# A two-layer encoder on eight cores: the last down projection with unsplit float32 weights in two column tiles

## The chip, the cores and the metric

One Trainium2 chip, all 8 cores of it (two dies of four). The 512 tokens are cut into eight chunks of 64, and each core computes the 64 output rows of one chunk, with as many earlier tokens as it needs; the cores exchange nothing. The metric is the device time of the slowest core in microseconds. Lower is better.

## The reference

The change lies in the second layer's feed-forward block and touches nothing ahead of it but the queues that feed it. Cut to that:

```python
def conv_ffn(h, w_up, conv_w, conv_b, w_down):
    T = h.shape[1]
    u = h @ w_up                                   # 1024 -> 2 * 2816
    up = jnp.pad(u, ((0, 0), (CONV_WIDTH - 1, 0), (0, 0)))
    c = conv_b + sum(up[:, i:i + T] * conv_w[i] for i in range(CONV_WIDTH))
    g, val = jnp.split(c, 2, axis=-1)
    return (jax.nn.gelu(g) * val) @ w_down         # 2816 -> 1024

x = x + conv_ffn(rms_norm(x, norm_ffn[1]), ...)
return rms_norm(x, norm_final)
```

Everything is float32. `w_down` of this layer is 2816 x 1024: 22 row blocks of 128 rows, 512 KB each.

## The kernel before

It is a hand-ordered program: each engine has its own instruction stream, and semaphores tie them together.

**Weights.** All weights come from HBM in 196 units of up to 128 x 1024 float32, loaded in a fixed order by one queue (SyncE, line 557) into a ring of raw buffers `w_raw` (13 of them from `U_X` on). The last 66 units are the second layer's up projection, `U_UP1` to `U_UP1 + 43`, in 11 groups of 4, and its down projection, `U_DN1` to `U_DN1 + 21`, one unit for each row block. A matmul of float32 values is done as three (or, here, four) faster ones on rounded parts: ScalarE copies a unit rounded into `w_hi` (`hi(u)`, line 643), VectorE writes the rest, `w_raw - w_hi`, into `w_lo` (`lo(u)`, line 952), and TensorE multiplies by both. There are 8 buffers of each (`AHEAD`), so that the split of a unit may run 8 split units ahead of TensorE. The units in the list `WHOLE` are not split: TensorE multiplies their raw float32 values. Before, these are two units of the first layer and the fourth unit of each of the up projection's groups 2 to 10.

**When a raw buffer is free.** The load of unit u goes into the buffer of unit u - 13. If that unit is split, SyncE waits for its `lo` (`w_lo_ready`); if it is in `WHOLE`, for TensorE to be done with it (`unit_done`).

**The up projection** (`moving_unit`, lines 1294 to 1296 and, for whole units, 1532). TensorE runs group i into one bank; ScalarE takes it out as `u_tok` (`u_evac`, line 878), TensorE transposes it (`turn_group`, line 1649), ScalarE and VectorE do the convolution in `cv1` (lines 886 and 1239), ScalarE the gelu of the gates (892) and VectorE the product (1245). Each group gives two row blocks of the down projection's left operand.

**The down projection** (line 1673). `y1[:, k, :]` is 128 wide: columns 0 to 63 hold the rounded product (ScalarE, line 896), columns 64 to 127 the rest of it (VectorE, line 1250), for the 64 tokens. With it as the stationary operand, `w_hi` and `w_lo` are streamed past it, 512 columns at a time, into two banks `B_FIN` and `B_FIN + 1`, so output rows 0 to 63 take the high part's share and rows 64 to 127 the low part's. Both banks start with the residual `x3`, put into rows 0 to 63 by a float32 matmul with `own_rows` (line 1666; its columns 64 to 127 are zero). `turn_group(10)` is put in after row block 1. Behind the last block the two halves of the rows are added (ScalarE copies rows 64 to 127 into `low_sum`, line 925; VectorE adds, 1277), squared and summed (928), the root and its inverse are taken (932, 1281), and the scaled result (1284) is written out.

**Order of the splits.** In both feed-forward phases of this layer ScalarE and VectorE go through the same iterations i = 0 to 12: units 4i + 8 to 4i + 11 from `U_UP1` on are split (`hi_later`, `lo_later`), with the group work between them. What is left of the splits stands behind that loop.

Of the kernel before, what the change touches and what calls it, by code (L numbers as in the profile page):

```python
# [22 lines left out]
F32 = mybir.dt.float32  # L23
F32R = mybir.dt.float32r
ACT = mybir.ActivationFunctionType
ALU = mybir.AluOpType
# [3 lines left out]
P = 128  # L30
# [4 lines left out]
CHUNK = 64  # L35
# [7 lines left out]
FC = DFF // P  # L43
# [26 lines left out]
U_UP0 = U_OUT0 + KC  # L70
# [3 lines left out]
U_UP1 = U_OUT1 + KC  # L74
U_DN1 = U_UP1 + UP
U_END = U_DN1 + FC
# [3 lines left out]
AHEAD = SPL + SPLX  # L80
# [8 lines left out]
GT = T // P  # L89
NG = UP // GT  # L90
WHOLE_KC = KC // GT
WHOLE_PAIRS = (0,)
WHOLE = [U_UP0 + 2 * i + k for i in WHOLE_PAIRS for k in range(2)] + [U_UP1 + GT * i + GT - 1 for i in range(2, NG)]


SEQ0 = """
# [42 lines left out]
def raw_slot(u):  # L139
    return u % RAW0 if u < U_X else (RAW0 + u - U_X) % RAW  # L140


def splits_to(u):

    return sum(v not in WHOLE for v in range(u + 1))


def split_slot(u):
    return u % SPL if u < U_S else (SPL + splits_to(u) - 1 - U_S) % AHEAD
# [8 lines left out]
def loads_to(u):  # L158

    return sum(raw_slot(v) == raw_slot(u) for v in range(u + 1))  # L160
# [32 lines left out]
def trunk(nc, xT, w_mix0, w_mix1, w_up, w_up1, w_down0, small, wg2, bias, w_down1, gain_row, out):  # L193
    ctx = ExitStack()
    with ctx:
        def sb(name, shape, dt=F32, where=ctx):
            return where.enter_context(nc.sbuf_tensor(name, shape, dt))

        def sem(name):
            return ctx.enter_context(nc.semaphore(name))  # L200
# [17 lines left out]
        w_raw = [sb(f"w_raw{r}", [P, UC]) for r in range(RAW0)]  # L218
        w_hi = [sb(f"w_hi{s}", [P, UC], F32R) for s in range(SPL)]
        w_lo = [sb(f"w_lo{s}", [P, UC], F32R) for s in range(SPL)]  # L220
# [52 lines left out]
        h_whole = sb("h_whole", [P, WHOLE_KC, WIN2])  # L273
        u_tok = [sb(f"u_tok{k}", [WIN2, T]) for k in range(2)]
        cv1 = [sb(f"cv1{k}", [P, GT, CHUNK]) for k in range(2)]
        y1 = sb("y1", [P, FC, 2 * CHUNK], F32R)
        sums = sb("sums", [WIN2, 4])
        base = sb("base", [WIN2, 2])
        rms = sb("rms", [WIN2, 2])
# [25 lines left out]
        ps = ctx.enter_context(nc.psum_tensor("ps", [P, 8, T], F32))  # L305
# [21 lines left out]
        B_FIN = 0  # L327


        w_loaded = [sem(f"w_loaded{r}") for r in range(RAW)]  # L330
        w_hi_ready = sem("w_hi_ready")
        w_lo_ready = sem("w_lo_ready")
        unit_done = sem("unit_done")
# [107 lines left out]
        tap2 = sem("tap2")  # L441
        gelu1 = sem("gelu1")
        mul1 = sem("mul1")
        y1_hi = sem("y1_hi")
        y1_lo = sem("y1_lo")
        fin_done = sem("fin_done")
        low_copied = sem("low_copied")
        fin_ready = sem("fin_ready")
# [29 lines left out]
        def half(n):  # L478
            return slice(n * T, (n + 1) * T)

        def group_unit(i):

            return U_UP1 + GT * i
# [139 lines left out]
        def _(act):  # L623
            s = nc.scalar

            def hi(u):

                if u in WHOLE:
                    return
                cols = down0_cols(u)  # L630
                if u == 0:
                    act.wait_ge(first_loaded, 16)
                    s.activation(w_hi[0][:, 0:T], w_raw[0][:, 0:T], ACT.Copy).then_inc(first_hi, 1)
                    act.wait_ge(w_loaded[0], 16)
                    s.activation(w_hi[0][:, T:UC], w_raw[0][:, T:UC], ACT.Copy).then_inc(w_hi_ready, 1)
                    return
                act.wait_ge(w_loaded[raw_slot(u)], 16 * loads_to(u))
                before = held_before(split_slot, u, SPLIT)
                if before is not None:
                    act.wait_ge(unit_done, before + 1)  # L640
                if u == U_S:
                    mixer_done(act)
                s.activation(w_hi[split_slot(u)][:, 0:cols], w_raw[raw_slot(u)][:, 0:cols], ACT.Copy).then_inc(w_hi_ready, 1)  # L643
# [29 lines left out]
            for step in SEQ0:  # L673
                name, i = step_of(step)
# [9 lines left out]
                elif name == "be":  # L684
                    n = MIX0[i][0]
# [132 lines left out]
            for step in SEQ1:  # L818
                name, i = step_of(step)
# [15 lines left out]
                elif name == "exp":  # L835
# [3 lines left out]
                    for n in range(tiles.start, tiles.stop):  # L839
                        ins = s.activation(pr[:, n, :], sc[:, n, :], ACT.Exp, bias=nm[:, n:n + 1], accum_out=rs[:, n:n + 1])  # L840
                    ins.then_inc(c_exp, 1)
                elif name == "tc":
                    act.wait_ge(c_t, i + 1)
                    ins = s.activation(prT[:, 4 * i:4 * i + 4, :].rearrange("p n k -> p (n k)"), ps[:, B_T[i], :], ACT.Copy)
                    if i == 1:
                        ins = s.activation(prT[:, NT - 1, :], ps[:, B_TX, P:2 * P], ACT.Copy)
# [34 lines left out]
            def mid_group(i):  # L881
                act.wait_ge(u_turned, i + 1)
                if i >= 2:
                    act.wait_ge(y1_lo, i - 1)
                for k in range(GT):
                    s.activation(cv1[i % 2][:, k, :], ut_ps(i, k)[:, HALO:WIN2], ACT.Identity,
                                 bias=tap(1, GT * i + k, 3), scale=tap(1, GT * i + k, 2)).then_inc(mid1, 1)
# [3 lines left out]
                gates = cv1[i % 2][:, 0:GT:2, :]  # L891
                s.activation(gates, gates, ACT.Gelu_apprx_tanh).then_inc(gelu1, 1)

            def y1_hi_part(i):
                act.wait_ge(mul1, i + 1)
                s.activation(y1[:, 2 * i:2 * i + 2, 0:CHUNK], cv1[i % 2][:, 1:GT:2, :], ACT.Copy).then_inc(y1_hi, 1)

            def hi_later(u):
                if u < U_END:
                    hi(u)  # L900

            for i in range(NG + 2):
                first = group_unit(i) + AHEAD
                if 1 <= i <= NG:
                    u_evac(i - 1)
                hi_later(first)
                if i >= 3:
                    y1_hi_part(i - 3)
                hi_later(first + 1)
                if i >= 2:  # L910
                    gelu_group(i - 2)
                hi_later(first + 2)
                hi_later(first + 3)
                if 1 <= i <= NG:
                    mid_group(i - 1)
            y1_hi_part(NG - 1)
            for u in range(group_unit(NG + 2) + AHEAD, U_END):
                hi(u)


            s.activation(warm[:, :], eps_col[:, :], ACT.Sqrt)
            for n in range(2):
# [14 lines left out]
        def _(dve):  # L937
            v = nc.vector

            def lo(u):  # L940

                if u in WHOLE:
                    return
                cols = down0_cols(u)
                if u == 0:
                    for cols, high, low in ((slice(0, T), first_hi, first_lo), (slice(T, UC), w_hi_ready, w_lo_ready)):
                        dve.wait_ge(high, 1)
                        v.tensor_tensor(w_lo[0][:, cols], w_raw[0][:, cols], w_hi[0][:, cols].bitcast(F32),
                                        ALU.subtract).then_inc(low, 1)
                    return  # L950
                dve.wait_ge(w_hi_ready, splits_to(u))
                v.tensor_tensor(w_lo[split_slot(u)][:, 0:cols], w_raw[raw_slot(u)][:, 0:cols],  # L952
                                w_hi[split_slot(u)][:, 0:cols].bitcast(F32), ALU.subtract).then_inc(w_lo_ready, 1)
# [288 lines left out]
            def product_group(i):  # L1242
                dve.wait_ge(gelu1, i + 1)
                gates, values = cv1[i % 2][:, 0:GT:2, :], cv1[i % 2][:, 1:GT:2, :]
                v.tensor_tensor(values, values, gates, ALU.mult).then_inc(mul1, 1)

            def y1_lo_part(i):
                dve.wait_ge(y1_hi, i + 1)
                two = slice(2 * i, 2 * i + 2)
                v.tensor_tensor(y1[:, two, CHUNK:2 * CHUNK], cv1[i % 2][:, 1:GT:2, :], y1[:, two, 0:CHUNK].bitcast(F32),  # L1250
                                ALU.subtract).then_inc(y1_lo, 1)

            def lo_later(u):
                if u < U_END:
                    lo(u)

            for i in range(NG + 2):
                first = group_unit(i) + AHEAD
                if i >= 2:
                    conv_group(i - 2)  # L1260
                lo_later(first)
                lo_later(first + 1)
                if i >= 3:
                    y1_lo_part(i - 3)
                lo_later(first + 2)
                if i >= 2:
                    product_group(i - 2)
                lo_later(first + 3)
            y1_lo_part(NG - 1)
            for u in range(group_unit(NG + 2) + AHEAD, U_END):  # L1270
                lo(u)


            dve.wait_ge(gain_loaded, 16)
            for n in range(2):
# [13 lines left out]
        def _(pe):  # L1289
# [374 lines left out]

            for n in range(2):
                mm(ps[:, B_FIN + n, :], own_rows[:, :], x3[:, half(n)], start=True, stop=False, skip_group_check=True)
            for k in range(FC):
                u = U_DN1 + k
                pe.wait_ge(w_lo_ready, splits_to(u))
                pe.wait_ge(y1_lo, k // 2 + 1)  # L1670
                for n in range(2):
                    for part in (w_hi, w_lo):
                        ins = mm(ps[:, B_FIN + n, :], y1[:, k, :], part[split_slot(u)][:, half(n)], start=False, stop=k == FC - 1,
                                 skip_group_check=True)
                    if k == FC - 1:
                        ins.then_inc(fin_done, 1)
                if k < FC - 1:
                    ins.then_inc(unit_done, 1)
                if k == 1:
                    turn_group(NG - 1)  # L1680


# [119 lines left out]
```

## Time and profile before

| | us |
|---|---|
| time of the kernel, median of three runs | 517.88 (516.84 to 518.12) |
| span of the profiled execution, slowest core (core 1) | 512.8 |
| spans of the eight cores in it | 505.2 to 512.8 |
| median time less that span | 5.1 |
| busy: TensorE / VectorE / ScalarE | 480.9 / 374.9 / 347.2 |

The span runs from the first to the last instruction of a core. The profiled execution has no separate time from outside; what lies around its span is taken as the 5.1 us between it and the median. The share of time in which TensorE is busy (94%) is an average over stages; the change lies in the last 35 us, and its worth is read there.

### The profile page before, as it was taken

The page shows a single profiled execution, that of the slowest core. Times are in us where ns is not written, and L with a number is a line of the kernel's source. Part 1 is how long each engine was busy: PE and PEld are TensorE (multiplying, and loading weights), DVE is VectorE, ACT ScalarE, POOL GpSimd, SP SyncE. Part 2 cuts the span into 40 slices and gives each one's busy share as a digit, 9 for nine tenths or more (in the row PEclk, how much of TensorE's full clock was granted, in tenths as well). Part 3 has the DMA queues.
Part 4 walks back from the last instruction along what each step waited for, and adds up shares of the span by engine and source line. Part 5 has one row for each costly group of instructions (what it writes and reads, how often), then busy time and mean ns, then how long its engine had stood idle before and what let it go on. Part 6 is the DMA issues. An engine that isn't in the chain of part 4 may idle for free.

```text
span 512.8 us, 7765 instructions; the slowest of 8 cores (505.2 to 512.8 us)
## 1 busy us (share of the span) xinstructions
PE 480.9 (94%) x2847; PEld 398.0 (78%) x2847; DVE 374.9 (73%) x650; ACT 347.2 (68%) x572; POOL 17.0 (3%) x38
## 2 busy tenths in 40 slices
PE   6989999999989896999999999999996899999993
PEld 5975768888778796989999999999776555555662
DVE  4953462224562985899999998777796579988995
ACT  6766751514365861878888887556686599888975
POOL 3002030000010100000000000000000000000000
PEclk8896879999989999799999999999999899999997
DMA  7962022313220169699776555899996585999991
GB/s 208 336 232 83 1 84 82 120 46 116 91 82 1 43 208 315 200 305 333 236 226 189 165 165 146 256 272 319 305 337 198 151 243 167 309 336 338 338 319 36
DMA packets 31144, 101.74 MB, mean 198 GB/s; under 512 B 3505, under 2 KB 4674, under 8 KB 31106
## 3 DMA queue, kind: packets, MB, share of 16 engines
q1 hardware_dynamic: 30738, 100.37, 62.8%
q10 hardware_dynamic: 368, 0.87, 0.6%
q8 instruction: 23, 0.38, 0.3%
q14 instruction: 15, 0.12, 0.1%
HBM read 100.96 MB, written 0.26 MB: 197 GB/s over the span
## 4 chain that ended last, share of the span: by engine, by line
PE 66%; DVE 13%; DMA 7%; ACT 6%; SPq 3%; issue 3%; DVEq 0%; ACTq 0%
PE ps L1301 21%; PE ps L1303 10%; PE ps L1294 8%; PE ps L1295 8%; PE ps L1296 8%; DMA w_raw<-w_down 5%; DVE w_lo L952 5%; ACT w_hi L643 3%; PE ps L1532 2%; DMA w_raw<-w_mix 2%; DVE sbA L1020 2%; PE ps L1377 1%; PE ps L1401 1%; DVE rinv L968 1%; SPq L569 1%
## 5 line engine op out<-in xcount | busy, mean ns | idle before, releaser
L952 DVE TENSOR_TENSOR w_lo<-w_raw,w_hi 128x1024 fp32r<-128x1024 f32 (+2 forms) x183 | 208.3, 1159 | 68.9 <-ACT w_hi L643 68.4
L643 ACT ACTIVATE w_hi<-w_raw 128x1024 fp32r<-128x1024 f32 (+2 forms) x183 | 180.8, 1006 | 64.1 <-PE ps L1296 44.1
L1301 PE MATMUL ps<-h_parts,w_hi 128*128 128x388 f32 x336 | 98.6, 364 | 1.2 <-DVE us L1109 1.2
L1303 PE MATMUL ps<-h_parts,w_lo 128*128 128x194 f32 x336 | 85.3, 254 | 0.0
L1301 PEld LDWEIGHTS ps<-h_parts,w_hi 128*128 128x128 f32 x336 | 63.4, 189 | 1.5 <-DVE us L1109 1.4
L1303 PEld LDWEIGHTS ps<-h_parts,w_lo 128*128 128x128 f32 x336 | 64.3, 191 | 0.0
L1301 PE MATMUL ps<-y,w_hi 128*128 128x384 f32 x176 | 50.5, 361 | 0.0
L1303 PE MATMUL ps<-y,w_lo 128*128 128x192 f32 x176 | 44.0, 250 | 0.0
L1294 PE MATMUL ps<-h_hi,w_hi 128*128 128x194 f32 (+1 forms) x112 | 39.0, 349 | 3.0 <-DVE h_lo L991 2.4
L1294 PE MATMUL ps<-w_hi,h_parts 128*66 128x512 f32 (+1 forms) x102 | 41.8, 410 | 0.0
L1295 PE MATMUL ps<-w_lo,h_parts 128*66 128x512 f32 (+1 forms) x102 | 38.4, 376 | 0.0
L1296 PE MATMUL ps<-w_hi,h_parts 128*66 128x512 f32 (+1 forms) x102 | 38.2, 375 | 0.0
L1295 PE MATMUL ps<-h_lo,w_hi 128*128 128x194 f32 (+1 forms) x112 | 36.9, 329 | 0.0
L1296 PE MATMUL ps<-h_hi,w_lo 128*128 128x194 f32 (+1 forms) x112 | 36.7, 327 | 0.0
L1294 PE MATMUL ps<-w_hi,h_hi 128*128 128x512 f32 (+1 forms) x96 | 35.5, 370 | 0.0
L1295 PE MATMUL ps<-w_lo,h_hi 128*128 128x512 f32 (+1 forms) x96 | 34.6, 361 | 0.0
L1296 PE MATMUL ps<-w_hi,h_lo 128*128 128x512 f32 (+1 forms) x96 | 34.5, 360 | 0.0
L1303 PEld LDWEIGHTS ps<-y,w_lo 128*128 128x128 f32 x176 | 33.6, 191 | 0.0
L1301 PEld LDWEIGHTS ps<-y,w_hi 128*128 128x128 f32 x176 | 33.0, 188 | 0.0
L1120 DVE SCALAR_TENSOR_TENSOR cv<-us,par,cv 128x192 f32<-128x192 f32 x88 | 30.6, 402 | 0.0
L1294 PEld LDWEIGHTS ps<-h_hi,w_hi 128*128 128x128 f32 x112 | 22.8, 204 | 9.4 <-issue 4.1
L785 ACT ACTIVATE cv<-us,par 128x192 f32<-128x192 f32 x44 | 21.7, 542 | 6.3 <-DVE us L1109 6.3
(243 smaller groups left out, 828.1 us busy)
## 6 DMA issues: line engine op xcount, KB each, us to landing
w_raw<-w_up SPq DMA_DIRECT2D x88, 512.0 KB, 8.0
w_raw<-w_mix SPq DMA_DIRECT2D x52, 512.0 KB, 6.5
w_raw<-w_down SPq DMA_DIRECT2D x22, 512.0 KB, 9.7
w_raw<-w_down SPq DMA_DIRECT2D x16, 384.0 KB, 3.9
w_raw<-w_down SPq DMA_DIRECT2D x16, 320.0 KB, 3.8
xv<-xT SPq DMA_DIRECT2D x8, 256.0 KB, 7.5
x<-xT SPq DMA_DIRECT2D x1, 776.0 KB, 14.5
bias_sb<-bias ACTq DMA_DIRECT2D x1, 576.0 KB, 10.1
```

What stands on the lines that cost most here:

```text
L569: sp.dma_start(wg2_sb[:, :], wg2).then_inc(wg2_loaded, 16)
L643: s.activation(w_hi[split_slot(u)][:, 0:cols], w_raw[raw_slot(u)][:, 0:cols], ACT.Copy).then_inc(w_hi_ready, 1)
L785: s.activation(cv[i % 2][:, k, :], us[i % 2][:, k, HALO:WIN0], ACT.Identity, bias=tap(0, 2 * i + k, 3), scale=tap(0, 2 * i + k, 2)).then_i ...
L952: v.tensor_tensor(w_lo[split_slot(u)][:, 0:cols], w_raw[raw_slot(u)][:, 0:cols], w_hi[split_slot(u)][:, 0:cols].bitcast(F32), ALU.subtract ...
L1020: v.tensor_tensor_scan(A[:, 0:ZN][:, ::-1], A[:, 0:ZN][:, ::-1], sbR[:, :][:, ::-1], 1.0, ALU.mult, ALU.max).then_inc(sb_left, 1)
L1120: v.scalar_tensor_tensor(acc, us[i % 2][:, k, HALO - back:WIN0 - back], tap(0, 2 * i + k, 2 - back), acc, ALU.mult, ALU.add).then_inc(conv ...
L1294: mm(dst, w[0], m[0], start=first, stop=False, skip_group_check=shared)
L1295: mm(dst, w[0], m[1], start=False, stop=False, skip_group_check=shared)
L1296: return mm(dst, w[1], m[0], start=False, stop=last, skip_group_check=shared)
L1301: mm(ps[:, bank, 0:2 * n], w[0], hi_lo.rearrange("p a t -> p (a t)"), start=first, stop=False, skip_group_check=True)
L1303: return mm(ps[:, bank, 0:n], w[1], hi_lo[:, 0, :], start=False, stop=last, skip_group_check=True)
L1532: ins = mm(dst, h_whole[:, k, :], w_raw[raw_slot(u)][:, k * T:(k + 1) * T], start=False, stop=k == WHOLE_KC - 1)
```

## The change

The 22 units of the last down projection join `WHOLE`. ScalarE and VectorE no longer split them, `y1` is 64 wide and written once, in float32, by the product itself, and the two copies that split it go (`y1_hi_part`, `y1_lo_part`). TensorE takes the row blocks in 11 pairs: block 2m with output rows 0 to 63 and block 2m + 1 with output rows 64 to 127, that is, in two column tiles of 64 columns each, both on all 128 rows of the array. The end of the kernel, which adds rows 0 to 63 and 64 to 127, stays as it is.

```diff
-WHOLE = [...] + [U_UP1 + GT * i + GT - 1 for i in range(2, NG)]
+WHOLE = ([...] + [U_UP1 + GT * i + GT - 1 for i in range(2, NG)]
+         + list(range(U_DN1, U_END)))
...
-        y1 = sb("y1", [P, FC, 2 * CHUNK], F32R)
+        y1 = sb("y1", [P, FC, CHUNK])
...
             def mid_group(i):
                 act.wait_ge(u_turned, i + 1)
                 if i >= 2:
-                    act.wait_ge(y1_lo, i - 1)
+                    act.wait_ge(mul1, i - 1)
...
-            def y1_hi_part(i):
-                act.wait_ge(mul1, i + 1)
-                s.activation(y1[:, 2 * i:2 * i + 2, 0:CHUNK], cv1[i % 2][:, 1:GT:2, :], ACT.Copy).then_inc(y1_hi, 1)
-
             def hi_later(u):
-                if u < U_END:
+                if u < U_DN1:
                     hi(u)
...
-            y1_hi_part(NG - 1)
-            for u in range(group_unit(NG + 2) + AHEAD, U_END):
-                hi(u)
...
-                v.tensor_tensor(values, values, gates, ALU.mult).then_inc(mul1, 1)
-
-            def y1_lo_part(i):
-                dve.wait_ge(y1_hi, i + 1)
-                two = slice(2 * i, 2 * i + 2)
-                v.tensor_tensor(y1[:, two, CHUNK:2 * CHUNK], cv1[i % 2][:, 1:GT:2, :], y1[:, two, 0:CHUNK].bitcast(F32),
-                                ALU.subtract).then_inc(y1_lo, 1)
+                v.tensor_tensor(y1[:, 2 * i:2 * i + 2, :], values, gates, ALU.mult).then_inc(mul1, 1)
...
-            for k in range(FC):
-                u = U_DN1 + k
-                pe.wait_ge(w_lo_ready, splits_to(u))
-                pe.wait_ge(y1_lo, k // 2 + 1)
+            def down1_pair(m):
+                for j in range(2):
+                    u = U_DN1 + 2 * m + j
+                    pe.wait_ge(w_loaded[raw_slot(u)], 16 * loads_to(u))
+                pe.wait_ge(mul1, m + 1)
                 for n in range(2):
-                    for part in (w_hi, w_lo):
-                        ins = mm(ps[:, B_FIN + n, :], y1[:, k, :], part[split_slot(u)][:, half(n)], start=False, stop=k == FC - 1,
-                                 skip_group_check=True)
...
+                    for j in range(2):
+                        k = 2 * m + j
+                        rows = slice(CHUNK * j, CHUNK * j + CHUNK)
+                        ins = mm(ps[rows, B_FIN + n, :], y1[:, k, :], w_raw[raw_slot(U_DN1 + k)][:, half(n)], start=False,
+                                 stop=k >= FC - 2, skip_group_check=True)
+                        if m < FC // 2 - 1 and n == 1:
+                            ins.then_inc(unit_done, 1)
+                        elif m == FC // 2 - 1 and j == 1:
+                            ins.then_inc(fin_done, 1)
+
+            for m in range(FC // 2):
+                down1_pair(m)
+                if m == 0:
                     turn_group(NG - 1)
```

The loading queue's code is not edited, but its waits follow from `WHOLE`. SyncE's stream at the loads of this down projection, before (13 units whose buffers come free by the up projection, then nine whose buffers were the down projection's own):

```order
L557 DMA w_raw<-w_down 128x1024 [waits unit_done]
L557 DMA w_raw<-w_down 128x1024 [waits w_lo_ready] x3
L557 DMA w_raw<-w_down 128x1024 [waits unit_done]
L557 DMA w_raw<-w_down 128x1024 [waits w_lo_ready] x9
L575 DMA out<-out_sb 64x512 [waits out_ready] x2
```

and after:

```order
L556 DMA w_raw<-w_down 128x1024 [waits unit_done]
L556 DMA w_raw<-w_down 128x1024 [waits w_lo_ready] x3
L556 DMA w_raw<-w_down 128x1024 [waits unit_done] x10
L574 DMA out<-out_sb 64x512 [waits out_ready] x2
```

The last nine loads wait for TensorE to be done with units 0 to 8 of this projection, where they waited for their splits. TensorE's stream at the start of the down projection, before:

```order
L1666 MATMUL ps<-x,own_rows 128x512 x2
L1673 MATMUL ps<-w_hi,y 128x512 [waits y1_lo,w_lo_ready]
L1673 MATMUL ps<-w_lo,y 128x512
L1673 MATMUL ps<-w_hi,y 128x512
L1673 MATMUL ps<-w_lo,y 128x512
```

and after (a row of 64 x 512 is a float32 matmul into 64 output rows):

```order
L1643 MATMUL ps<-x,own_rows 128x512 x2
L1654 MATMUL ps<-w_raw,y 64x512 [waits mul1,w_loaded6,w_loaded5]
L1654 MATMUL ps<-w_raw,y 64x512 x3
L1626 MATMUL ps<-ident,u_tok 128x66 [waits tap2,u_tok_ready]
L1626 MATMUL ps<-ident,u_tok 128x66 x3
L1654 MATMUL ps<-w_raw,y 64x512 [waits mul1,w_loaded8,w_loaded7]
```

A pair has four such matmuls and one wait, for both of its loads and its product, where a row block had four matmuls and a wait for its own split.

## Rows read from the trace of the kernel before

**Rows 1.** Chain that ended last, by time: start us, us, what
```profile
483.83 1.14 DVE w_lo L952
...
485.06 17.15 DMA w_raw<-w_down
...
502.23 1.07 ACT w_hi L643
...
503.32 1.24 DVE w_lo L952
...
504.60 0.75 PE ps L1673 x2
...
505.37 0.60 ACT low_sum L925
...
506.06 0.69 DVE fin L1277
...
506.78 0.95 ACT square L928 x3
```
**Rows 2.** Busy us by stage, core 1; clock, DMA share and GB/s stand last
```profile
428.00:432.00 4.00, 4.00 (x18) 2.03 (x17) 4.00 (x9) 3.58 (x9) 0.00 (x0) 1.00 0.00 0
...
442.00:452.00 10.00, 10.00 (x42) 5.30 (x41) 8.89 (x24) 8.74 (x18) 0.00 (x0) 1.00 1.02 339
...
...
482.00:492.00 10.00, 10.00 (x47) 8.04 (x47) 10.00 (x25) 9.28 (x16) 0.00 (x0) 1.00 1.01 315
```
**Rows 3.** Timeline of ScalarE: the splits of units 11, 15, 17, 19
```profile
486.19 1.06 ACT L643 ACTIVATE w_hi<-w_raw 128x1024 fp32r<-128x1024 f32 x1 [0.28 <-DMA w_raw<-w_down]
...
492.66 1.06 ACT L643 ACTIVATE w_hi<-w_raw 128x1024 fp32r<-128x1024 f32 x1 [0.58 <-DMA w_raw<-w_down]
...
496.24 1.06 ACT L643 ACTIVATE w_hi<-w_raw 128x1024 fp32r<-128x1024 f32 x1 [0.81 <-DMA w_raw<-w_down]
...
499.19 1.06 ACT L643 ACTIVATE w_hi<-w_raw 128x1024 fp32r<-128x1024 f32 x1 [0.31 <-DMA w_raw<-w_down]
```
**Rows 4.** Timeline of TensorE: down projection, start, block 2, block 16, last
```profile
480.95 0.80 PE L1673 MATMUL ps<-w_hi,y 128*128 128x512 f32 x1
...
483.43 0.48 PE L1673 MATMUL ps<-w_hi,y 128*128 128x512 f32 x1
...
496.74 0.50 PE L1673 MATMUL ps<-w_hi,y 128*128 128x512 f32 x1
...
505.40 0.39 PE L1673 MATMUL ps<-w_lo,y 128*128 128x512 f32 x1
```
**Rows 5.** Timeline of TensorE: two float32 matmuls, 512 columns, full width
```profile
459.55 1.88 PE L1532 MATMUL ps<-w_raw,h_whole 128*66 128x512 f32 x4
```
**Rows 6.** Line 1532 alone: duration ns min/median/max
```profile
L1532 PE MATMUL ps<-w_raw,h_whole x36: 591/592/595, 428.9 to 479.2; 128*66 128x512 f32 x36
```
**Rows 7.** Timeline of TensorE: four float32 matmuls, two column tiles by turns
```profile
394.54 0.66 PE L1573 MATMUL ps<-prT,v 128*64 128x128 f32 x8
```
**Rows 8.** Timeline of TensorE: four float32 matmuls, all in one column tile
```profile
180.25 1.04 PE L1401 MATMUL ps<-sbW,xv 128*64 128x128 f32 x8
```
**Rows 9.** Line 1573 alone: duration ns min/median/max, LDWEIGHTS and MATMUL
```profile
L1573 PEld LDWEIGHTS ps<-prT,v x16: 133/136/137, 394.5 to 395.7; 128*64 128x64 f32 x16
L1573 PE MATMUL ps<-prT,v x16: 272/273/323, 394.5 to 395.9; 128*64 128x128 f32 x16
```
**Rows 10.** Busy us of TensorE alone by stretch; clock, DMA share, GB/s
```profile
394.00:398.40 4.40, 1.77 (x25) 1.00 0.42 119
398.40:401.80 3.40, 3.33 (x8) 0.50 0.54 154
...
498.00:502.00 4.00, 2.84 (x10) 1.00 0.59 234
```
**Rows 11.** Timeline of VectorE: the last group's product
```profile
493.84 0.28 DVE L1245 TENSOR_TENSOR cv<-cv 128x128 f32<-128x128 f32 x1
```

More of the change, by code:

```diff
@@ L92 @@
 WHOLE_PAIRS = (0,)
-WHOLE = [U_UP0 + 2 * i + k for i in WHOLE_PAIRS for k in range(2)] + [U_UP1 + GT * i + GT - 1 for i in range(2, NG)]
+WHOLE = ([U_UP0 + 2 * i + k for i in WHOLE_PAIRS for k in range(2)] + [U_UP1 + GT * i + GT - 1 for i in range(2, NG)]
+         + list(range(U_DN1, U_END)))
 SEQ0 = """
@@ L443, in trunk @@
         mul1 = sem("mul1")
-        y1_hi = sem("y1_hi")
-        y1_lo = sem("y1_lo")
         fin_done = sem("fin_done")
@@ L906, in _ @@
                 hi_later(first)
-                if i >= 3:
-                    y1_hi_part(i - 3)
                 hi_later(first + 1)
@@ L1244, in product_group @@
                 gates, values = cv1[i % 2][:, 0:GT:2, :], cv1[i % 2][:, 1:GT:2, :]
-                v.tensor_tensor(values, values, gates, ALU.mult).then_inc(mul1, 1)
-            def y1_lo_part(i):
-                dve.wait_ge(y1_hi, i + 1)
-                two = slice(2 * i, 2 * i + 2)
-                v.tensor_tensor(y1[:, two, CHUNK:2 * CHUNK], cv1[i % 2][:, 1:GT:2, :], y1[:, two, 0:CHUNK].bitcast(F32),
-                                ALU.subtract).then_inc(y1_lo, 1)
+                v.tensor_tensor(y1[:, 2 * i:2 * i + 2, :], values, gates, ALU.mult).then_inc(mul1, 1)
             def lo_later(u):
-                if u < U_END:
+                if u < U_DN1:
                     lo(u)
@@ L1262, in _ @@
                 lo_later(first + 1)
-                if i >= 3:
-                    y1_lo_part(i - 3)
                 lo_later(first + 2)
@@ L1268, in _ @@
                 lo_later(first + 3)
-            y1_lo_part(NG - 1)
-            for u in range(group_unit(NG + 2) + AHEAD, U_END):
-                lo(u)
             dve.wait_ge(gain_loaded, 16)
@@ L1666, in _ @@
                 mm(ps[:, B_FIN + n, :], own_rows[:, :], x3[:, half(n)], start=True, stop=False, skip_group_check=True)
-            for k in range(FC):
-                u = U_DN1 + k
-                pe.wait_ge(w_lo_ready, splits_to(u))
-                pe.wait_ge(y1_lo, k // 2 + 1)
-                for n in range(2):
-                    for part in (w_hi, w_lo):
-                        ins = mm(ps[:, B_FIN + n, :], y1[:, k, :], part[split_slot(u)][:, half(n)], start=False, stop=k == FC - 1,
-                                 skip_group_check=True)
[L1675 to L1679, printed above, removed]
+            def down1_pair(m):
[3 more added lines that the diff above has]
+                pe.wait_ge(mul1, m + 1)
+                for n in range(2):
+                    for j in range(2):
[10 more added lines that the diff above has]
+                if m == 0:
                     turn_group(NG - 1)
```

## The prediction, written before the changed kernel ran

> **What bounds the kernel now.** I read first the chain that ended last, backwards from the end. Its last pieces are [rows 1]: a load of `w_raw` from `w_down` that was issued at 485.06 and took 17.15 us to land, at 502.20; then the split of that unit, 1.07 us on ScalarE and 1.24 on VectorE; then TensorE from 504.60, and from 505.34 the end of the kernel (copy, add, square and so on). A load of 512 KB that takes 17 us has stood in a queue. So I looked at the stages next [rows 2]. From 428 to 432 the DMA engines are idle; from 442 to 452 they are full (share 1.02, 339 GB/s), and from 482 to 492 too (1.01, 315 GB/s). In all three rows TensorE is busy as well, so the stages alone don't tell which of the two ends last. ScalarE's timeline does [rows 3]: its splits of units 15, 17 and 19 each begin after an idle time that a landing ended, at 492.66, 496.24 and 499.19. So the last units land every 1.5 to 1.8 us, while TensorE does a row block in (496.74 - 483.43) / 14 = 0.95 us [rows 4]. The bound of the last 20 us is the loading; behind its last landing come the split, the last block and the kernel's end, one after another.
>
> **What the change removes.** The split of the last unit: from the landing at 502.20 to TensorE's start at 504.60 are 2.40 us [rows 1], all of it on the path. The other 21 splits and the copies of `y1` lay beside the loading. Taking them away saves nothing as long as the loads land when they did.
>
> **What it adds: the cost of a pair.** A float32 matmul stands in the trace as two records. Two such matmuls of 512 columns at full width take 1.88 us for four records, of which the last one alone is 0.59 [rows 5, 6]; so a record starts every (1.88 - 0.59) / 3 = 0.43 us. A pair has four such matmuls, eight records: 3.43 us if they go one by one, half of it, 1.72 us, if the two column tiles work at once. The trace of before has this case, though with 128 columns: four float32 matmuls in two column tiles, all 128 rows and one bank, take 0.66 us [rows 7], four in one tile 1.04 us [rows 8]. Less the 0.27 of the last record [rows 9] that is 0.39 / 7 = 0.056 us a record against 0.77 / 7 = 0.110: the two tiles overlap fully. I take 1.72 us (bounds 1.72 and 3.43), as this row has the same form in all but the columns. Before, two row blocks took 1.90. So TensorE's own work is hardly changed, 11 x 1.72 = 18.9 us for 22 x 0.95 = 20.9.
>
> That row is where I weigh a rule. The Trainium skill, in "TensorE: Matmul & The Clock Gate", section "The mechanism" of its part on packing small matmuls, says that a weight load overlaps with matmuls in flight only if it goes to other rows of the array. Here both tiles hold all 128 rows. In the row, eight loads of 0.136 us and eight records fit into 0.66 us, less than the loads would take alone, 1.09 us, so the trace doesn't agree. What such a rule would cost is a rival below.
>
> **When TensorE gets to each pair.** Its down projection begins at 480.95; the first two blocks with the four transposes behind them took until 483.43 [rows 4]. With 1.72 for 1.90 the second pair can begin at about 483.2, and pair m at 483.2 + 1.72 (m - 1). Pair 7 needs units 14 and 15, there at 492.66 [rows 3]: it could begin at 493.5, so nothing waits up to here. It ends at 495.2; pair 8 waits for unit 17 (496.24) and ends at 498.0; pair 9 waits for unit 19 (499.19) and ends at 500.9; pair 10 waits for the last landing, 502.20. TensorE has over a microsecond to spare ahead of each of the last three, which also hides the switches between full width and column tiles. It would set the end only if a pair took over (502.2 - 481.2) / 10 = 2.1 us.
>
> **The waits that are new.** The loads of units 13 to 21 now wait for pairs 0 to 4 rather than for splits. SyncE can issue unit 13 at the end of pair 0, 480.95 + 1.9 = 482.9. Unit 11 landed at 486.19 [rows 3] and unit 12 after it, so over 3 us of transfers are then still queued, and the engines don't run dry. Later issues come in twos every 1.72 us, landings every 1.5 to 1.8 each, so the queue grows again; unit 21 is issued at about 490, 12 us before it lands. Behind these waits in SyncE's queue stand only the loads themselves and the output. Cost nothing, covered by the queue; without that cover each microsecond dry is a microsecond. Pair m also waits for product m. The last product was done at 494 before [rows 11], later than it will be with the splits gone, and pair 10 needs it at 502.
>
> **The end.** Pair 10 begins at 502.25. Its first half (512 output columns) is done after a first record that starts the pipeline (0.05 more, 0.323 for 0.272 in [rows 9]), one spacing and one record: 502.25 + 0.05 + 0.43 + 0.59 = 503.3, the second 0.86 later, at 504.2. Before: 504.60 + 0.75 = 505.34 and 505.79 [rows 1, 4]. So the first half comes 2.0 us earlier and the second 1.6. Before, the second half waited behind the copy, add and square of the first. Now the first is copied at 503.35 to 503.95 and added by 504.74 (0.60 and 0.69, [rows 1]); the second is copied at 504.2 to 504.8 and can be added from 504.9. That is about 0.1 us after the adder is free, so of the 2.0 us 1.9 are left. **Sum:** -1.9 us, made against the span of 512.8; with the 5.1 us around it this execution is at the median of 517.88, and the forecast is 516.0 us, 0.36% less. About 0.3% (1.55 us) is what a measurement of this kernel can tell from no change, so the forecast lies barely beyond it.
>
> **Rivals.**
>
> *The loads get faster with the splits gone.* Each split reads and writes the same memory that the loads write. For it: the rate was 339 GB/s in 442 to 452 and 315 in 482 to 492 [rows 2]. Against it: both engines were nearly as busy with splits in the fast stretch (8.9 and 8.7 of 10 us). At 339 rather than 315 the last ten loads (5.2 MB, 16.6 us) take 15.5 us: another -1.1, 514.9 us.
>
> *The clock falls in the new gaps.* TensorE now stands idle for over a microsecond ahead of each of the last three pairs. In 394 to 398.4 it was busy 1.77 of 4.40 us, and the granted clock of the next stretch was 0.50, its 1.2 GHz level; in 498 to 502 it was busy 2.84 of 4.00 at 1.00 [rows 10]. What it does after gaps like the new ones no row shows. If only the last pair ran at 1.2 GHz, its second half would be done at 505.9, as before: 517.8 us. If pairs 8 to 10 did, 3.43 us each from 496.25, it would be at 506.6: 518.6 us.
>
> *The queue runs dry* between units 12 and 13, if a queue of three loads is too short for full rate. One microsecond lost gives 517.0; it decides against the change from 1.9 us on.
>
> *The column tiles take turns at 512 columns* (the other side). 3.43 us a pair: 480.95 + 11 x 3.43 + 0.5 = 519.2 for TensorE's end, for 505.79: +13 us, 531 us. It decides from 2.1 us a pair on to bind, and from about 2.3 on to be slower. Against it: [rows 7, 8].
>
> *Weight loads stand bare.* Eight of 0.136 us a pair [rows 9] make 2.81 us: 480.95 + 11 x 2.81 + 0.5 = 512.4, +6.6, 524 us. Against it: the same rows. It is what the rule quoted above would give.
>
> **How the numbers follow.** The forecast 0.66 (its own range 515.4 to 516.8), faster loads 0.14, clock 0.08, dry queue 0.04, tiles by turns 0.04, bare weight loads 0.02, the rest 0.02 for what I don't see. Faster: 0.14 and some seven in ten of the forecast, whose middle is only 0.3 us inside the bound: 0.60. Slower: the two TensorE rivals and the worst of clock and queue, 0.08. The rest, 0.32, is the same. The range reaches from the faster loads to the clock rival: 514.6 to 518.2.
>
> **What the profile after would show.** Landings at the old times (last near 502.2 on the core like this one); matmuls of `y1` 64 wide whose records start in twos every 0.43 us; TensorE idle ahead of pairs 8, 9 and 10, released by the loads; no split after the up projection; `low_sum` at about 1.1 us behind the last landing, not 3.2; clock 1.00 until then. I am wrong if a pair takes much over 1.72 us, if the landings move, or if the end of the kernel doesn't shift with its first half.

## The result and the profile after

| | before | after |
|---|---|---|
| time, median | 517.57 us (four runs, 516.84 to 518.12) | 513.43 us (four runs, 512.54 to 515.68) |
| profiled execution, slowest core | span 512.8 | span 510.7, time 512.54 |
| spans of its eight cores | 505.2 to 512.8, mean 509.2 | 504.5 to 510.7, mean 507.2 |

The ratio is 0.9931 [0.9905, 0.9957]: 4.1 us less, where 1.9 were forecast. 513.4 lies below the range of 514.6 to 518.2, so the prediction was wrong. The table already holds a hint: in the mean of their eight cores the two profiled executions differ by 2.0 us, about half of what the medians differ by. (The forecast was made from the first three of the four runs of before, whose median was 517.88.) In some executions, of before and of the change alike, the cores of one die, or of both, run at a lower granted clock and the time is longer; all medians below are over all executions, ratios and means leave those out.

The chain that ended last, on core 2 (start us, us, what), stands against [rows 1]:

```profile
483.43 0.40 PE ps L1626 x4
483.83 12.19 PE ps L1654 x56
496.02 0.64 issue
496.67 1.94 PE ps L1654 x8
498.60 0.61 issue
499.21 1.94 PE ps L1654 x8
501.15 0.82 issue
501.97 1.95 PE ps L1654 x8
...
503.95 0.60 ACT low_sum L914
...
504.57 0.69 DVE fin L1254
```

Seven pairs without a gap (56 records in 12.19 us, 1.74 a pair), then three pairs with a wait ahead of each: pairs 8, 9 and 10, as forecast. "issue" is time for which this view names no releaser; the trace of the transfers does. The last unit landed at 501.88, and its pair began at 501.97. No split stands between them, where [rows 1] have 2.40 us.

The first half of the result is copied 1.21 us behind the landing, as ScalarE's timeline shows (before it was 505.37 - 502.20 = 3.17):

```profile
503.09 0.59 ACT L914 ACTIVATE low_sum<-ps 64x512 f32<-64x512 f32 x1 [14.41 <-PE ps L1654]
503.95 0.59 ACT L914 ACTIVATE low_sum<-ps 64x512 f32<-64x512 f32 x1 [0.26 <-PE ps L1654]
```

The rows by stage that answer to [rows 2] (us; busy time and count of PE, PEld, DVE, ACT, POOL; clock, DMA share, GB/s), core 2:

```profile
428.00:432.00 4.00, 4.00 (x18) 2.02 (x17) 4.00 (x9) 3.58 (x9) 0.00 (x0) 1.00 0.01 1
442.00:452.00 10.00, 10.00 (x42) 5.30 (x41) 8.56 (x23) 8.32 (x15) 0.00 (x0) 1.00 0.93 299
482.00:492.00 10.00, 10.00 (x52) 3.41 (x50) 1.92 (x9) 3.09 (x7) 0.00 (x0) 1.00 0.99 303
```

From 482 to 492 VectorE falls from 10.00 to 1.92 us and ScalarE from 9.28 to 3.09, and the transfers are no faster: 303 GB/s for 315. The loading still bounds the last 20 us.

The weight loads and the matmuls of the new line (duration min/median/max in ns) answer to [rows 6, 8, 9]:

```profile
L1654 PEld LDWEIGHTS ps<-w_raw,y x88: 132/137/137, 481.5 to 502.9; 128*64 128x64 f32 x88
L1654 PE MATMUL ps<-w_raw,y x88: 592/592/644, 481.5 to 503.3; 128*64 128x512 f32 x88
```

The length of one record is unchanged (0.592 us), but 56 of them pass in 12.19 us, 0.218 us each.

### The profile page after: what moved, and what is told of

It is laid out like the page before. It is cut to its first block, busy times and chain, and to the rows that moved or that the text cites. A ratio compares the mean times of both kernels' runs of the same rounds, so it can differ in the third digit from the quotient of the medians.

```text
span 510.7 us, 7666 instructions; the slowest of 8 cores (504.5 to 510.7 us)
## 1 busy us (share of the span) xinstructions
PE 477.3 (93%) x2847; PEld 385.7 (76%) x2847; DVE 347.8 (68%) x617; ACT 323.9 (63%) x539; POOL 16.9 (3%) x38
## 4 chain that ended last, share of the span: by engine, by line
PE 76%; DVE 11%; ACT 5%; DMA 4%; issue 3%; SPq 0%; DVEq 0%; ACTq 0%
PE ps L1278 21%; PE ps L1271 10%; PE ps L1280 10%; PE ps L1272 9%; PE ps L1273 9%; PE ps L1654 4%; DVE w_lo L941 3%; PE ps L1509 3%; DMA w_raw<-w_mix 2%; ACT w_hi L642 2%; DMA xv<-xT 2%; DVE sbA L1009 2%; PE ps L1354 1%; PE ps L1378 1%; PE ps L1355 1%
## 5 line engine op out<-in xcount | busy, mean ns | idle before, releaser
L941 DVE TENSOR_TENSOR w_lo<-w_raw,w_hi 128x1024 fp32r<-128x1024 f32 (+2 forms) x161 | 182.1, 1154 | 67.8 <-ACT w_hi L642 67.6
L642 ACT ACTIVATE w_hi<-w_raw 128x1024 fp32r<-128x1024 f32 (+2 forms) x161 | 157.3, 999 | 59.8 <-PE ps L1273 44.2
```

## Experiments

Each group below ran on one chip with its own executions of the kernel before. "Mean of the cores" is the mean of the eight spans over the executions that the ratio counts, set against that of before in the same group. It is steadier than the time, which is that of the slowest of eight; a difference of two such means is still uncertain by 0.3 to 0.6 us (one standard error).

**1. The change again.** Nothing is edited.

> The changed kernel again, in five rounds, since the median moved by 4.1 us (517.57 to 513.43) where the two profiled executions have the slowest core's end only 2.1 us apart. Theory A (only what stands behind the last landing got shorter, 10.58 us before and 8.81 after): the difference of the medians is 1.8 to 2.2 us, and the profiled execution of before was an early one. Theory B (the last loads also land earlier without the splits): the difference is 3 to 4 us again, and the slowest core's last landing is 1 to 2 us earlier than before.

Before now had a median of 516.45 us (29 runs), not 517.57; the change 514.22 (12 runs), ratio 0.9961 [0.9928, 0.9993], mean of the cores 508.87 for 510.63, -1.76. A last repeat, some time later, gives the same:

> The changed kernel once more, on whatever chip this is. Theory A (the worth of the change is 1.78 us per core, and the 4.1 us between the first two medians was the scatter of single executions and too few of them): the mean over all cores' spans is 1.4 to 2.2 us below that of the kernel before in the same call, and the ratio is about 0.9965, as in the second comparison (0.9961). Theory D (3 to 4 us are real and the second comparison was the odd one): 3 us or more below.

511.9 us for 513.68, ratio 0.9978 [0.9949, 1.0007], mean of the cores -2.16. With it went a control, the kernel before without an edit:

> The kernel before, unchanged, against itself: what a comparison of five rounds shows where there is no difference. Theory A: ratio within 0.998 to 1.002, single executions spread over 5 us, and the time of an execution is 1.8 us above its slowest core's span, not 5.1.

513.04 us, ratio 1.0022 [0.9990, 1.0054], mean of the cores -0.31. So an unedited kernel is read here as up to 0.2% away from itself, just outside what I had expected of it, and the change as faster by 1.8 to 2.2 us in the mean of the cores (2.2 and 1.8 by the medians), not by 4.1. By its time alone the last repeat would leave open whether the change is faster at all, as its interval reaches 1.0007.

**2. The splits come back, with nobody waiting for them.** ScalarE and VectorE split 20 of the 22 units again at the places of old, and the loads of units 13 to 21 wait for these splits too; TensorE doesn't read the results.

```diff
+            def idle_hi_part(k):
+                ...
+                s.activation(w_hi[at][:, :], w_raw[raw_slot(u)][:, :], ACT.Copy).then_inc(idle_hi, 1)
+            def idle_lo_part(k):
+                dve.wait_ge(idle_hi, k + 1)
+                v.tensor_tensor(w_lo[at][:, :], w_raw[raw_slot(u)][:, :], w_hi[at][:, :].bitcast(F32), ALU.subtract)...
```

> The changed kernel, in which ScalarE and VectorE split 20 of the 22 units of the last down projection as before, into buffers that nobody reads; the loads of units 13 to 21 wait for these splits too. It does the same work for the output. Theory A: as the changed kernel (within 0.5 us of it), since the splits lie beside the loading. Theory B (split traffic slows the loads): 1.5 to 2 us slower than the changed kernel, and the landings of the last ten units further apart than without it.

514.88 us, ratio 0.9969 [0.9946, 0.9991], mean of the cores 508.42: not above the change without them (508.87; each of the two is uncertain by 0.3). The last ten units landed 1.56 us apart in the mean of its eight profiled cores, for 1.61 in the repeat of the change and 1.61 before. Its stages on core 6, where both engines are busy again and the loads are no slower:

```profile
482.00:492.00 10.00, 8.95 (x38) 3.06 (x38) 9.23 (x18) 8.66 (x17) 0.00 (x0) 1.00 1.00 313
492.00:502.00 10.00, 9.77 (x46) 2.96 (x42) 9.87 (x17) 7.91 (x10) 0.00 (x0) 1.00 0.97 342
```

and those of the change on core 4 of its repeat:

```profile
482.00:492.00 10.00, 10.00 (x50) 3.54 (x50) 1.92 (x9) 3.09 (x7) 0.00 (x0) 1.00 1.00 311
492.00:502.00 10.00, 6.49 (x30) 1.86 (x26) 0.00 (x0) 0.00 (x0) 0.00 (x0) 1.00 0.82 277
```

The "faster loads" rival falls: it wanted 1.1 us more with the splits than without, and splits beside the loading cost it nothing that can be measured.

**3. Only the later issue of the loads**, on the kernel before:

```diff
-                if before in WHOLE:
+                if before in WHOLE or (before is not None and before >= U_DN1):
```

> The kernel before with one edit: the loads of units 13 to 21 of the last down projection wait for TensorE to be done with the unit in their buffer rather than for its split. Theory A: same as before, within 0.3%, as 3 us of transfers are queued when unit 13 may be issued. Theory C (a long queue of one core takes bandwidth from the others, and issuing later gives the slowest core more of it): 1 to 2 us faster than before. If the queue runs dry, it is slower by up to 1 us.

516.25 us, ratio 1.0014 [0.9983, 1.0044], mean of the cores -0.30. The split of the last unit stands on the path, as it did before (core 1):

```profile
506.04 1.07 ACT w_hi L643
...
507.14 1.24 DVE w_lo L952
```

So the later waits neither cost nor give anything that can be measured.

**4. Both blocks of a pair in one column tile.** All 44 matmuls go to output rows 0 to 63, which leaves the upper rows out of the product:

```diff
-                        rows = slice(CHUNK * j, CHUNK * j + CHUNK)
+                        rows = slice(0, CHUNK)
```

> The changed kernel with both row blocks of a pair in output rows 0 to 63, so in one column tile, one after another; rows 64 to 127 keep their zero. All theories: a pair takes 3.43 us rather than 1.73, TensorE ends 15 to 17 us later and sets the end, the loads have long landed; span of the slowest core 522 to 526 us. If it is not slower, the column tiles were not what overlapped.

527.88 us in a single execution, mean of the cores 522.2, slowest span 526.1 (522 to 526 were expected). The timeline of TensorE on core 5 (start, us, what):

```profile
484.82 34.55 PE L1654 MATMUL ps<-w_raw,y 128*64 128x512 f32 x80
```

80 records in 34.55 us are 0.432 each, twice the 0.218 of the change. This is what the column tiles are worth, and what the rival "column tiles take turns" would have cost: with it the change would have been 11.5 us slower than before (522.2 for 510.63), not faster; 13 were worked out.

**5. Only the last pair unsplit.** If what counts is the split of the last unit, the other 20 can keep theirs.

```diff
-WHOLE = [...] + [U_UP1 + GT * i + GT - 1 for i in range(2, NG)]
+WHOLE = [...] + [U_UP1 + GT * i + GT - 1 for i in range(2, NG)] + [U_END - 2, U_END - 1]
...
-            for k in range(FC):
+            for k in range(FC - 2):
...
+                for j in range(2):
+                    rows = slice(CHUNK * j, CHUNK * j + CHUNK)
+                    ins = mm(ps[rows, B_FIN + n, :], y_end[:, j, :], w_raw[raw_slot(U_END - 2 + j)][:, half(n)], start=False,
+                             stop=True, skip_group_check=True)
```

> The kernel before, with only the last two row blocks of the last down projection unsplit and in two column tiles; the first 20 are split and multiplied as before. Theory A (all of the gain is the split that no longer stands behind the last landing): the end of a core lies 8.8 us behind its last landing, as in the changed kernel, not 10.6, and the mean over all cores' spans falls by the same 1.8 us. Theory B' (the 20 other splits matter too, through the loads or the waits): half of it or less.

512.3 us for 513.39, ratio 0.9961 [0.9926, 0.9997], mean of the cores -1.77 (uncertain by 0.5). That number is as large as for all 11 pairs, but the traces don't bear it out in full: from the last landing to the end it took 9.15 to 9.89 us, mean 9.54, not the expected 8.8, so 1.0 us less than the 10.58 of before. The rest of the 1.77 no trace accounts for, and it lies within the scatter. The chain on core 7 shows why the end follows later than expected:

```profile
480.79 15.55 DMA w_raw<-w_down
...
496.37 1.07 ACT w_hi L644
...
497.46 1.24 DVE w_lo L952
...
498.74 1.20 PE ps L1673 x4
499.94 1.89 PE ps L1684 x8
```

Here the last unit is not the bound. The one ahead of the pair is: its split still lies on the path, and TensorE reaches the pair by way of it. So one pair in 11 gives more than half of what stands behind the last landing, not all of it. That part of my expectation was wrong.

**6. What is worth more: loading earlier.** In the row from 428 to 432 the transfers stand idle, for want of a free buffer, and every later landing depends on them. A raw buffer more (`RAWX = 8`), one whole unit of the up projection fewer, whose buffer then comes free at its split (`range(3, NG)` in `WHOLE`), or both:

> The changed kernel with 14 raw buffers instead of 13 (the narrower y1 leaves the room). If the end is set by the last 42 loads, which begin when TensorE has done with the whole unit of the up projection's group 2 (431 us on a core like the one profiled before) and run without a gap, each load may be issued one unit earlier: the first of the stretch some microseconds earlier, the last landing 1 to 1.5 us earlier, and the mean of the cores' spans 1 to 1.5 us below the changed kernel's. If TensorE sets the end, no change.

> The changed kernel with the fourth unit of the up projection's group 2 split again (whole units from group 3 on), so that the load into its buffer waits for its split and not for TensorE. The idle time of the DMA engines ahead of that load (428 to 432 us in the profile of before) shrinks by 2 to 3 us, the last landing comes 1.5 to 2.5 us earlier, and TensorE, 0.3 us quicker in that group, then has less idle time ahead of the last pairs. If TensorE becomes the bound, the gain stops at about 2.5 us.

> Both edits. If loads and TensorE are the only bounds, the last landing is 3 us or more earlier, TensorE stands idle ahead of no pair but perhaps the last, and the gain over the changed kernel is 2 to 3 us, little more than with one of them.

| against before (513.39) | median us | ratio | mean of the cores |
|---|---|---|---|
| buffer | 512.04 | 0.9954 [0.9911, 0.9997] | -3.04 |
| whole unit | 511.02 | 0.9953 [0.9919, 0.9987] | -2.53 |
| both | 508.95 | 0.9908 [0.9878, 0.9939] | -4.63 |

The change itself didn't run in this group; against its -1.76 and -2.16 of the other two, the buffer adds about 1.1, as expected though uncertain by 0.6, and the whole unit about 0.6, less than expected. Both together add over 2. The gap in the transfers has moved, on core 3 of the kernel with both:

```profile
424.00:428.00 4.00, 4.00 (x22) 2.49 (x21) 4.00 (x12) 4.00 (x7) 0.00 (x0) 1.00 1.02 417
428.00:432.00 4.00, 4.00 (x19) 2.39 (x18) 4.00 (x12) 3.91 (x9) 0.00 (x0) 1.00 0.61 246
432.00:436.00 4.00, 4.00 (x19) 1.99 (x17) 4.00 (x8) 3.77 (x8) 0.00 (x0) 1.00 0.06 17
436.00:440.00 4.00, 4.00 (x20) 2.20 (x19) 4.00 (x9) 3.31 (x7) 0.00 (x0) 1.00 0.95 277
```

The gap is hardly smaller on this core: the DMA share is 0.12 from 430 to 436, and it was 0.11 from 427 to 433 on core 1 of before. In the mean of the eight profiled cores it has shrunk by about 1 us: of 8.5 us around the end of the gap the DMA engines are idle for 4.2, for 5.1 to 5.4 in both profiles of the change and in that of before. And it lies later, with more of the weights already there: 37 loads stand behind it instead of 42, at about 1.6 us each.

One step more (`RAWX = 9`, `range(4, NG)`):

> The changed kernel with 15 raw buffers and whole units from the up projection's group 4 on. If the loads are still the bound in the kernel with 14 buffers (its DMA engines stand idle for 3 us once, at 432 to 435 us), the last landing comes 1 to 2 us earlier again and the mean of the spans is 5 to 6.5 us below the kernel before. If TensorE or the splits of the up projection have become the bound, it stays at the 4.6 us of that kernel or loses some of it, since ScalarE and VectorE have one more unit to split.

508.05 us for 513.68, ratio 0.9905 [0.9872, 0.9939], mean of the cores -5.16. The gap has moved on again, to 440 to 444 on core 5, with 32 loads behind it, and is down to 3.1 idle us of 8.5 in the mean of the cores:

```profile
428.00:432.00 4.00, 4.00 (x22) 2.49 (x21) 4.00 (x9) 4.00 (x9) 0.00 (x0) 1.00 0.97 285
432.00:436.00 4.00, 4.00 (x22) 2.45 (x21) 4.00 (x12) 3.75 (x8) 0.00 (x0) 1.00 0.98 292
436.00:440.00 4.00, 4.00 (x21) 2.43 (x20) 4.00 (x12) 3.76 (x8) 0.00 (x0) 1.00 0.95 325
440.00:444.00 4.00, 4.00 (x15) 1.91 (x14) 4.00 (x10) 4.00 (x8) 0.00 (x0) 1.00 0.13 54
```

It gives only half a microsecond more than the kernel with both, and its last landings come half a microsecond earlier (493.6 for 494.1 in the mean of the eight profiled cores), not 1 to 2. The -5.16 lies in the range expected for a loading bound, but the chain has no wait left ahead of the last pair:

```profile
489.80 9.89 PE ps L1654 x46
...
499.72 0.60 ACT low_sum L914
```

On seven of its eight cores the end now follows the last landing by 9.8 to 10.8 us, not 8.8: on these the pairs set the end, and the bound has gone from the loading to TensorE. These two are the fastest versions here, 4.4 and 5.6 us below the medians of before in their groups; they were not run side by side.

## Why the prediction was wrong

**The step that failed** is the last one of the sum: "made against the span of 512.8; with the 5.1 us around it this execution is at the median of 517.88, and the forecast is 516.0 us". What lies around the slowest span is not 5.1 us. In the executions whose spans are known the time less the slowest span is 1.8 us on average (1.75 to 1.81 for each kernel), before and after alike. The profiled execution of before, at 512.8, thus took about 514.6 us, 3.3 less than the median that I set it equal to. The difference of 1.9 was worked out on one execution and taken off a number that belonged to others. Off its own time it gives 512.7, near the 513.43 measured; with single executions that scatter by 2 us, such nearness would have been luck in part.

Nor is the median itself a firm base. Single executions of before scatter by 1.7 to 2.1 us (standard deviation); its medians were 517.57, 516.45, 513.39 and 513.68, and of these 516.45 and 513.68 came from one chip at two times. The range, 514.6 to 518.2, held the rivals' terms but nothing for this. With four executions on each side the difference of the medians is uncertain by over 1 us; the two repeats, 23 executions against 51 of before, put it at 2.2 and 1.8. I read the 4.1 as the 1.8 below and the scatter of four executions: the first four of before average 517.5 us, 1.5 above the 516.0 of the repeat, and the four of the change 513.8, 0.6 below its 514.4. That this is all, is argued and not shown. Whether the first four of before also stood under some condition of that chip, no run tells.

**The mechanism held.** From the last landing to the end it took 10.57 to 10.59 us on all eight cores of before, and 8.81 to 8.84 on cores 1, 2, 4, 6 and 7 after: -1.78 us. In both repeats seven of the eight cores show 8.79 to 8.82. The other cores (0, 3 and 5 here, one in each repeat, none of them the slowest) took 9.34 to 10.82 us, for the reason given under the clock below; with them the mean over the cores is 9.0 to 9.1, or 1.5 to 1.6 less than before. (In the copy of before one core of eight lay higher too, at 11.24.) The landings did not move beyond the scatter: from the issue of the 42nd load from the end (the first behind the gap at 428 to 432) to the last landing the mean of the cores is 71.5 us before, 72.0 after and 71.7 in the first repeat.

**Its terms, one by one.**

- *The split of the last unit, 2.40 us off the path.* Right; 0.09 us are left between landing and TensorE (501.88 to 501.97).
- *1.72 us a pair.* Right: 1.74. The two column tiles overlap fully at 512 columns too, which the run with one tile shows by its 0.432 us a record. The trace also goes against the rule quoted from the Trainium skill, "TensorE: Matmul & The Clock Gate", section "The mechanism", as [rows 7] did: eight weight loads of 0.137 us and eight records pass in 1.74 us on all 128 rows. By that rule the prediction had estimated 2.81.
- *Waits ahead of pairs 8, 9 and 10.* Right, but with 0.64, 0.61 and 0.82 us in place of "over a microsecond to spare". One cause is that a pair which stands alone takes 1.94 us, as its last record runs out with nothing behind it, where the prediction added 1.72; the other is that units 17, 19 and 21 landed at 496.58, 499.12 and 501.88 on this core, closer together than before.
- *Loads issued later cost nothing.* Right in sum (run 3), not in detail: on core 2 unit 13 was issued at 483.46 and landed at 490.05, 3.1 us behind unit 12. Units 14 to 21 then landed every 1.48 us, which made up most of it: from unit 11 to unit 21 it took 16.4 us, for 16.0 on core 1 of before.
- *The end: 1.9 of 2.0 us left.* Off by 0.1. The first copy came 1.96 us sooner, but before, the two adds of `fin` overlapped back to back (1.28 us for both); now the second waits for its own copy (504.57), and 0.18 are given back rather than 0.1. Hence 1.78.
- *The clock.* The rival did occur, on cores 0, 3 and 5 (last pair 2.65, 2.98 and 2.49 us), not on the slowest. On core 3 unit 19 landed 3.49 us behind unit 18, and TensorE stood still for 2.77 us; the chain there is

```profile
491.01 2.77 issue
493.78 2.48 PE ps L1654 x8
...
496.34 2.98 PE ps L1654 x8
```

and by stage (here of TensorE alone: us, busy time and count; clock, DMA share, GB/s)

```profile
489.00:495.00 6.00, 3.23 (x16) 1.00 0.83 245
495.00:498.40 3.40, 3.33 (x10) 0.50 0.08 29
```

The granted clock of the second stretch is 0.50, the 1.2 GHz level, and the last pair took 2.98 us for 1.95. The end came 9.84 us behind the last landing, not 8.81 (9.51 and 9.34 on the other two). Such a core had its landings early (496.25 for 501.88 on core 2), so that it didn't set the time. I had given this a chance of 0.08 as the case that decides; it is rather a tax of 0.5 to 2.0 us on some cores (2.0 on core 3 of the first repeat, behind a gap of 3.74 us).
- *Faster loads.* Shown wrong, by the splits done idle (experiment 2).

## What to carry to other kernels

Work out a change as a difference on one core, between two events that every core shows (here the last landing and the end): it was 1.78 us to a few hundredths of a microsecond on every core whose clock stayed at 1.00, where whole times scatter by 2. Then take it off a base that belongs to the same execution, and give the range a term for the scatter of the base, which here was as large as the effect. A chain that ends load, split, multiply is shortened by what follows the last landing alone, and one pair in 11 gives more than half of that; the split just ahead of the pair then holds it up. The larger gain lay 70 us earlier, where the transfers stood idle: it came from a shorter gap with fewer loads behind it, until TensorE became the bound.

## What the runs showed of the hardware

- Two float32 streams of 512 columns in two column tiles of 64, both on all 128 rows, run at full overlap: 0.218 us a record, against 0.432 in one tile.
- The clock stayed at 1.00 through gaps of 0.6 to 0.8 us between pairs (core 2), and on core 3 was at 0.50 in the stretch that followed a gap of 2.77 us. The length of a gap alone doesn't decide: it stayed at 1.00 through the last pair behind a gap of 2.61 us (run 2, core 1), and fell before the last pair was done behind one of 2.09 us (last repeat, core 4).
- One core's span varies by 2.5 to 3 us (standard deviation) among cores and executions of one kernel, the time of the kernel before, which is that of the slowest of eight, by 1.7 to 2.1, and two groups of runs of one kernel on one chip differed by 2.8 us in their medians.
